# One expert in half rows at the end of a sum over gathered experts, where two were

**Trace summary.** One profiled execution on the slowest core, in us unless ns is written; L12 is line 12 of the kernel. 1 busy time (PEld: TensorE's weight loads), 2 busy tenths in 40 slices (PEclk: granted clock), 3 DMA queues, 4 the chain that ended last, 5 costly groups with the idle time before them and its releaser, 6 DMA issues.

```text
span 192.8 us, 2136 instructions; the slowest of 8 cores (190.7 to 192.8 us)
## 1 busy us (share of the span) xinstructions
PE 101.1 (52%) x830; PEld 52.5 (27%) x830; DVE 88.2 (46%) x215; ACT 39.4 (20%) x72; POOL 49.6 (26%) x43
## 2 busy tenths in 40 slices
PE   0049989999998685565307003664303432144242
PEld 0038987884444232112103001111101111011101
DVE  1027798100124612962351989865443443535441
ACT  0255827203052131040004021100000000000031
POOL 1000370310000000442342324463452525455000
PEclk9999997899999998555555555555555555555555
DMA  5999999999999999999999999999999999999940
GB/s 144 274 305 317 337 338 345 347 352 342 335 342 350 323 353 341 345 360 303 311 338 332 343 345 345 333 342 343 349 338 335 352 333 347 342 333 334 257 150 27
DMA packets 9090, 61.11 MB, mean 317 GB/s; under 512 B 1012, under 2 KB 1140, under 8 KB 2168
## 3 DMA queue, kind: packets, MB, share of 16 engines
q0 software_dynamic: 4896, 33.56, 51.7%
q1 hardware_dynamic: 3320, 21.12, 32.4%
q10 hardware_dynamic: 864, 6.31, 10.1%
HBM read 60.85 MB, written 0.13 MB: 316 GB/s over the span
## 4 chain that ended last, share of the span: by engine, by line
DMA 67%; PE 18%; issue 4%; ACT 3%; POOL 3%; DVE 3%; POOLq 1%; ACTq 0%; SPq 0%; DVEq 0%
DMA ring<-in_experts,expert 42%; DMA ring<-in_stream 19%; DMA ring<-in_experts,late_rows 6%; PE psum L701 4%; PE psum L762 2%; PE psum L763 2%; PE psum L764 2%; PE psum L782 2%; POOL lo L271 1%; POOL ring L344 1%; ACT hi L369 1%; ACT squares_keys L378 1%; POOLq L75 1%; DVE ring L652 1%; PE psum L724 1%
## 5 line engine op out<-in xcount | busy, mean ns | idle before, releaser
L701 PE MATMUL psum<-ring,spread 128*32 128x256 f32 x256 | 31.2, 634 | 63.2 <-DVE spread L659 60.6
L334 POOL DMA_INDIRECT ring<-in_experts,expert x30 | 37.4, 1247 | 92.7 <-DVE expert L624 40.2
L652 DVE SCALAR_TENSOR_TENSOR ring<-ring,x_wide 128x1024 f32<-128x1024 f32 x32 | 38.9, 1224 | 36.3 <-DMA ring<-in_experts,expert 34.9
L701 PEld LDWEIGHTS psum<-ring,spread 128*32 128x32 f32 x256 | 9.4, 158 | 84.4 <-DVE spread L659 74.2
L449 ACT ACTIVATE gelu<-dots,stats 128x2 f32<-128x2 f32 (+1 forms) x17 | 5.0, 296 | 79.3 <-DVE ring L652 79.3
L701 PE MATMUL psum<-ring,ffn_T 128*32 128x256 f32 x128 | 12.0, 509 | 7.3 <-DMA ring<-in_stream 6.9
L271 POOL TENSOR_TENSOR lo<-ring,hi 128x1024 fp32r<-128x1024 f32 x3 | 7.3, 2426 | 30.8 <-ACT hi L369 30.8
L716 PE MATMUL psum<-h_T,ring 128*128 128x256 f32 x16 | 6.3, 581 | 12.4 <-DVE h_T L494 12.4
L521 DVE TENSOR_REDUCE stats<-psum 128x2 f32<-128x512 f32 x1 | 0.7, 692 | 17.9 <-PE psum L803 17.9
L716 PEld LDWEIGHTS psum<-h_T,ring 128*128 128x128 f32 x16 | 4.8, 309 | 13.5 <-DMA ring<-in_stream 12.4
L369 ACT ACTIVATE hi<-ring 128x1024 fp32r<-128x1024 f32 x7 | 7.3, 1053 | 5.9 <-PE psum L764 2.6
(11 more groups left out here) (161 smaller groups left out, 140.4 us busy)
## 6 DMA issues: line engine op xcount, KB each, us to landing
ring<-in_stream SPq DMA_DIRECT2D x18, 1024.0 KB, 19.2
ring<-in_stream ACTq DMA_DIRECT2D x5, 1024.0 KB, 31.2
x_cols<-in_all_T ACTq DMA_DIRECT2D x1, 1038.0 KB, 11.1
squares_keys<-in_keys SPq DMA_DIRECT2D x2, 512.0 KB, 12.2
ring<-in_stream SPq DMA_DIRECT2D x2, 512.0 KB, 17.7
ring<-in_experts,expert POOLq DMA_INDIRECT x30, 11.7
out_x<-x_att SPq DMA_DIRECT2D x1, 128.0 KB, 1.8
ring<-in_experts,late_rows POOLq DMA_INDIRECT x4, 11.8
```

Source lines behind the costliest of these rows:

```text
L334: pool.indirect_dma_start(ring[:, 2 * home(g):2 * home(g) + 2, :].rearrange("p a d -> p (a d)"), None, experts, bass.IndirectOffsetOnAxis( ...
L652: dve.scalar_tensor_tensor(down_of(g), down_of(g), 1.0, x_wide[:, :, :].rearrange("p c n -> p (c n)"), ALU.mult, ALU.mult, accum_out=dots[ ...
L701: done = pe.matmul(target[c * OWN:(c + 1) * OWN, :], left, rows[:, c * QUARTER:(c + 1) * QUARTER], start=start, stop=stop)
```

**Starting point.**

- timed runs, us: 198.2, 198.23, 194.91 (median 198.2)
- profiled execution, us: 194.56
- its span, slowest core, us: 192.8 (the others from 190.7)
- busy: PE, DVE, POOL, ACT: 52%, 46%, 26%, 20%
- DMA: bytes, mean rate: 61.11 MB, 317 GB/s
- chain that ended last: DMA, PE: 67%, 18%
- of it the gathers of whole rows, of half rows: 42%, 6%

**Reference program.**

```python
eidx = jnp.take_along_axis(cidx, pos, axis=-1)
g = jax.nn.softmax(top_s, axis=-1)
u = expert_down[eidx]
act = jax.nn.gelu(jnp.einsum("chkd,cd->chk", u, xc), approximate=False)
vv = expert_up[eidx]
return jnp.einsum("chk,chkd->cd", g * act, vv)
```

**Patch.** Only expert 31 comes as half rows. Its down row is gathered between 29 and 30, then 30 as a whole row, then the up row of 31. `LAST` is the order in which the two are weighed and added: 31, then 30. ScalarE, VectorE and TensorE all go through `LAST` in place of 30, 31.

```diff
-LATE = 2
+LATE = 1
+LAST = GATHERS - 1, GATHERS - 2
...
-    late = GATHERS - LATE
-    return g // GROUP if g < late else late // GROUP + g - late
+    singly = GATHERS - len(LAST)
+    return g // GROUP if g < singly else singly // GROUP + LAST.index(g)
...
             for g in range(GATHERS - LATE):
                 if g % EARLY == 0:
                     pool.wait_ge(experts_ready, g // EARLY + 1)
+                if g == GATHERS - LATE - 1:
+                    pool.wait_ge(late_ready, 1)
+                    wait_home(GATHERS - 1)
+                    wait_down(pool, g - DEPTH)
+                    pool.indirect_dma_start(
+                        down_of(GATHERS - 1), None, halves,
+                        bass.IndirectOffsetOnAxis(ap=late_rows[:, 0, 0:1], axis=0)).then_inc(late_down[0], 16)
                 wait_home(g)
                 if g >= DEPTH:
                     wait_down(pool, g - DEPTH)
...
-            pool.wait_ge(late_ready, 1)
-            for i in range(LATE):
-                wait_home(GATHERS - LATE + i)
-                wait_down(pool, GATHERS - LATE - DEPTH)
-                pool.indirect_dma_start(
-                    down_of(GATHERS - LATE + i), None, halves,
-                    bass.IndirectOffsetOnAxis(ap=late_rows[:, 0, i:i + 1], axis=0)).then_inc(late_down[i], 16)
-            wait_down(pool, GATHERS - LATE - DEPTH + 1)
-            for i in range(LATE):
-                pool.indirect_dma_start(
-                    up_of(GATHERS - LATE + i), None, halves,
-                    bass.IndirectOffsetOnAxis(ap=late_rows[:, 1, i:i + 1], axis=0)).then_inc(late_up[i], 16)
+            wait_down(pool, GATHERS - LATE - DEPTH)
+            pool.indirect_dma_start(
+                up_of(GATHERS - 1), None, halves,
+                bass.IndirectOffsetOnAxis(ap=late_rows[:, 1, 0:1], axis=0)).then_inc(late_up[0], 16)
...
-                act.wait_ge(dot_ready, g + size)
+                act.wait_ge(dot_ready, g + size if size == GROUP else GATHERS - len(LAST) + LAST.index(g) + 1)
...
-            for g in range(GATHERS - LATE, GATHERS):
+            for g in LAST:
                 dot_group(g, 1)
...
-                quarters(spread[:, g // TOPK, g % TOPK, :], up_of(g), end_ps, False, g == GATHERS - 1
+                quarters(spread[:, g // TOPK, g % TOPK, :], up_of(g), end_ps, False, g == LAST[-1]
...
-            for g in range(AHEAD, GATHERS):
+            for g in range(AHEAD, GATHERS - len(LAST)):
+                sum_up(g)
+            for g in LAST:
                 sum_up(g)
```

More of the change, by code:

```diff
@@ L326, in wait_home @@
                     pool.wait_ge(up_used, g - HOMES + 1)
+            halves = experts.rearrange("n (h d) -> (n h) d", h=2)
             for g in range(GATHERS - LATE):
@@ L337, in _ @@
                 ).then_inc(gathered[home(g)], 16)
-            halves = experts.rearrange("n (h d) -> (n h) d", h=2)
-            pool.wait_ge(late_ready, 1)
-            for i in range(LATE):
-                wait_home(GATHERS - LATE + i)
-                wait_down(pool, GATHERS - LATE - DEPTH)
-                pool.indirect_dma_start(
-                    down_of(GATHERS - LATE + i), None, halves,
-                    bass.IndirectOffsetOnAxis(ap=late_rows[:, 0, i:i + 1], axis=0)).then_inc(late_down[i], 16)
-            wait_down(pool, GATHERS - LATE - DEPTH + 1)
-            for i in range(LATE):
-                pool.indirect_dma_start(
-                    up_of(GATHERS - LATE + i), None, halves,
-                    bass.IndirectOffsetOnAxis(ap=late_rows[:, 1, i:i + 1], axis=0)).then_inc(late_up[i], 16)
+            wait_down(pool, GATHERS - LATE - DEPTH)
+            pool.indirect_dma_start(
+                up_of(GATHERS - 1), None, halves,
+                bass.IndirectOffsetOnAxis(ap=late_rows[:, 1, 0:1], axis=0)).then_inc(late_up[0], 16)
         @block.scalar
@@ L462, in _ @@
             act.preload_act_table(ACT.Gelu)
-            for g in range(AHEAD, GATHERS - LATE, GROUP):
+            for g in range(AHEAD, GATHERS - len(LAST), GROUP):
                 gelu_group(g)
-            for g in range(GATHERS - LATE, GATHERS):
+            for g in LAST:
                 gelu_group(g, 1)
```

**Predicted.** The prediction took the kernel to be bound by its gathers, by bytes rather than issuing. A landing 0.4 us sooner and 1.1 us more of sums gave +0.7 us, less a little: 195.4 us from 194.9, range 194.2 to 198.9.

**Effect.** Change in run time: +0.53%.

| | before | after |
|---|---|---|
| median of 22 runs each, us | 194.66 | 195.49 |
| range, us | 194.01 to 198.36 | 194.65 to 200.23 |
| ratio after to before, 95% interval | | 1.0053 [1.0034, 1.0072] |
| span of the profiled execution, us | 192.8 | 193.2 |

The change makes the kernel slower by half a per cent, about 1.0 us by the ratio (0.66 to 1.40 us by its interval).

A forecast was written before the change was run, and what follows sets the result against it.

The forecast's parts named there:

- Two sums follow the last landing, 1.1 us more.: TensorE's end: the up row of 31 lands last and 31 is summed before 30, so two sums follow; 1.1 us more.
- Expert 30 is weighed 0.5 us after the last landing, hidden under the sum of 31.: Expert 30's product, gelu and weighing take 1.8 us from its landing, perhaps 1.3 us before the last; no added time.
- Whole rows for 30 save 0.4 us on the last landing, if the half rows are what moves slower.: End of the gathers: whole rows for 30 save half of the 0.8 us between 7.4 and 6.6, about 0.4 us.
- Issuing is off the path.: POOL's gather issue: the last half gather is out long before and takes 11.65 us to land; bytes decide, not the instruction saved.
- The sum is +0.7 us, the forecast 195.4 us, no change.: Whole kernel: -0.4 + 1.1 = +0.7 us, less a little without gaps; 195.4 us from 194.9, within 2% at chance 0.92.
- The range ends at the upper level at which the kernel before was timed.: Whole kernel time: 194.2 to 198.9 us, from a gain a little above the loss to the upper of two timed levels.

**Why the prediction was wrong.**

The forecast was 195.4 us from 194.9, "no change at 2%". The kernel is slower by 0.53% (0.34 to 0.72%), 195.49 us against 194.66. That 195.4 lies so near 195.49 is in part luck: the base was taken 0.24 us too high and the step too small.

**The main cause is that the sums of both last experts now stand behind the last landing.** Before, the up row of 30 landed ahead of that of 31 and was summed in between, so one sum was left: 1.14 us from the start of that sum to the end norm. Now TensorE takes 31 first, whose up row is the last to land, and 30, weighed or not, queues behind it: 1.99 us, on each of the 8 cores. With only this order changed in the kernel before, and all its gathers kept, the ratio was 1.0049 [1.0009, 1.0089], as large as the whole loss, and the mean span of the cores grew by 1.02 us (0.87 to 1.17). With three sums behind instead of one the span grew by 2.57 us (2.31 to 2.84), and from the start of the sum that the last landing releases to the end norm it was 3.69 us.

Step by step:

- *Two sums follow the last landing, 1.1 us more.* The mechanism held. The size was off: 0.85 us, since I took the price of a sum by itself (1.11 us) where 16 matmuls that run without a gap take 1.94 us and not twice as long.
- *Expert 30 is weighed 0.5 us after the last landing, hidden under the sum of 31.* It held: on the slowest core the last landing released TensorE at 186.86 and the weighing ended at 187.33. Freeing the sum of 31 from its landing laid this weighing bare: the ratio was 1.0024 [0.9994, 1.0054], and the sum of 30 then began right behind it.
- *Whole rows for 30 save 0.4 us on the last landing, if the half rows are what moves slower.* About this size shows where nothing but the landing is left: with experts 30 and 31 gathered but not used, the mean core span over the timed runs was 0.56 us (0.30 to 0.81) shorter with the new gathers than with the old. In the kernels themselves it doesn't show clearly: from VectorE's product for gather 29 to the sum that the last landing releases it was 6.83 us after the change and 7.07 before, but 6.85 with the old gathers in two kernels in which only the order of the sums was changed. The reason is not shown. In the 9 us up to that sum the DMA moved 234 GB/s with four half gathers and 245 with the new mix, means of 8 cores that each range over 29 GB/s or more.
- *Issuing is off the path.* Not settled. The last gather was out 0.55 us after the start of the product of 27, where it had been 2.33 us (means of 8 cores), since it is now the only one that waits for the landing of 27. This goes with the new rows in every kernel here that has them, so it is a rival to the rows as the reason for a sooner landing.
- *The sum is +0.7 us, the forecast 195.4 us, no change.* This is the step that failed. The terms had a sign, and I let the sign go: +0.5 us, all of it loss, was called no change since it lay below 2%. The cut from 0.7 to 0.5 for sums without a gap fits the 0.25 us by which the second sum was cheaper. The traces have +0.61 us (0.85 less 0.24), the timed runs 0.66 us between the medians of their runs below 197 us and 1.0 us (0.66 to 1.40) by the ratio: a small loss that the sum had shown, and had put somewhat too low.
- *The range ends at the upper level at which the kernel before was timed.* That level was 198.2 us; 198.9 us is this level with the 0.7 us of the sum on top.

The Trainium skill (Perfetto Trace Analysis, section DMA Optimizations) says that larger DMA sizes saturate the HBM bandwidth better, and gives 2 KB grown to 4 or 8 KB as an example. By that rule a mix with whole rows of 8 KB would drain faster than half rows of 4 KB alone. These traces, with 245 GB/s for the mix and 234 for the half rows, differ that way by less than the cores differ among themselves, so they neither show nor exclude a gain between these two sizes.

What stays open: the terms and the times don't quite meet. A second sum at 0.85 us and a landing 0.56 us sooner would make the loss 0.3 us, and the timed runs have 0.66 to 1.0 us. With 30 whole, both half rows of 31 behind it and the old order of sums, the trace had the end norm 8.25 us after the product of 29, as the kernel before (8.21), yet the timed ratio was 1.0051 [1.0012, 1.0090] and the mean core span 0.57 us (0.41 to 0.74) longer. That is not explained. A later landing in this order of gathers isn't excluded: the two kernels that end with the landing have the orders of before and of after, and not this one.

**What to carry to other kernels.**

At the end of a queue of loads, count what can only run after the last landing, and put the consumer of the last load last: any work queued in order behind it on the same engine, ready or not, is added to the end (here 0.85 us for each sum so moved). A small sum of known sign is a forecast of direction; compare it with what the measurement can resolve, not with a round threshold. A rate that falls at the end is first to be compared in stretches of other piece sizes, and on all cores, before it is put down to the size of the pieces.

**What I had not expected of the hardware.**

When the gathers run out, the rate falls with either set of rows. In the 20 us up to the sum that the last landing releases, the mean of the 8 cores falls from 336 GB/s (first 11 us) to 234 (last 9 us) before the change, and from 342 to 245 after it. The DMA engines are then busy for 0.77 and 0.78 of the time, instead of 0.98 and 0.99. That some engines are done before others, and the last landing waits for the last of them, would fit this; no run here shows it.
